# First stage with DMA transposes of x and k and with part of the convolution's input projection

**Profile.** How to read it: one execution, slowest core, us unless ns; L and a number is a source line. 1 busy time by engine, 2 the same in 40 slices (tenths; PEclk the granted TensorE clock), 3 DMA queues, 4 the chain that set the end, 5 groups by cost and what they waited for, 6 DMA issues and landing times.

```text
span 1112.9 us, 24102 instructions; the slowest of 8 cores (1105.1 to 1112.9 us)
## 1 busy us (share of the span) xinstructions
PE 996.4 (90%) x7406; PEld 528.6 (47%) x7406; DVE 533.5 (48%) x1010; ACT 579.1 (52%) x1129; POOL 433.8 (39%) x598
## 2 busy tenths in 40 slices
PE   0767569999999998697899979999999999999998
PEld 0444345555556666454555534444444444444443
DVE  4677851242242332436977722717171717171717
ACT  2677669999999998646645546020303030303030
POOL 6888850000060000035979856150515051505050
PEclk9998969999999998887989999999999999999999
DMA  7722000000030000013446590813131313121007
GB/s 125 158 81 77 1 2 2 2 2 2 2 40 2 2 2 2 2 29 48 92 95 128 124 159 17 125 28 46 31 47 29 45 32 46 30 44 33 1 10 294
DMA packets 53854, 56.70 MB, mean 51 GB/s; under 512 B 28770, under 2 KB 39266, under 8 KB 53732
## 3 DMA queue, kind: packets, MB, share of 16 engines
q0 software_dynamic: 18736, 23.56, 14.6%
q1 hardware_dynamic: 34996, 31.58, 11.0%
HBM read 64.02 MB, written 8.39 MB: 65 GB/s over the span
## 4 chain that ended last, share of the span: by engine, by line
PE 64%; DVE 16%; POOL 9%; issue 7%; DMA 2%; ACT 1%; DVEq 0%; POOLq 0%; ACTq 0%; SPq 0%
DVE s_BIG L1485 12%; PE p_ps_l L572 10%; PE p_ps_z L1454 9%; PE p_ps_o L647 6%; PE p_psX L585 5%; PE p_ps_y L1454 4%; PE p_ps_yo L1454 4%; PE p_ps_o L1016 3%; POOL s_xn L472 3%; PE p_ps_o L1115 2%; PE p_ps_o L1117 2%; PE p_ps_o L1470 2%; PE p_ps_st L1470 2%; PE p_psC L610 2%; PE p_psC L619 1%
## 5 line engine op out<-in xcount | busy, mean ns | idle before, releaser
L669 ACT ACTIVATE s_PT<-p_ps_l 128x512 bf16<-128x512 f32 x512 | 276.3, 609 | 16.5 <-PE p_ps_l L572 12.6
L572 PE MATMUL p_ps_l<-s_QT,s_BIG 96*128 96x512 bf16 x512 | 199.2, 390 | 6.6 <-ACT s_PT L669 4.8
L914 POOL TENSOR_TENSOR s_QT<-s_t 128x512 bf16<-128x512 bf16 x128 | 132.7, 1038 | 116.5 <-ACT s_t L908 111.9
L908 ACT ACTIVATE s_t<-p_ps_z 128x512 bf16<-128x512 f32 x64 | 38.1, 596 | 263.9 <-PE p_ps_z L1454 259.2
L647 PEld LDWEIGHTS p_ps_o<-s_Vt,s_PT 128*128 128x128 bf16 x2048 | 124.7, 98 | 94.4 <-issue 11.4
L647 PE MATMUL p_ps_o<-s_Vt,s_PT 128*128 128x65 bf16 x2048 | 148.0, 195 | 0.4 <-ACT s_PT L669 0.4
L1485 DVE SCALAR_TENSOR_TENSOR s_BIG<-p_ps_st,s_ss,s_BIG 128x512 f32<-128x512 f32 x64 | 47.9, 749 | 204.0 <-PE p_ps_st L1470 199.0
L835 POOL TENSOR_SCALAR s_ssa<-s_ssa 128x4 f32<-128x4 f32 x4 | 0.9, 229 | 282.3 <-DVE s_attn L765 282.3
L1485 DVE SCALAR_TENSOR_TENSOR s_BIG<-p_ps_o,s_ss,s_BIG 128x512 f32<-128x512 f32 x128 | 95.1, 749 | 11.3 <-PE p_ps_o L1470 0.5
L585 PE MATMUL p_psX<-s_hT,s_wB 128*128 128x512 bf16 x256 | 97.1, 379 | 2.5 <-DVE s_TAB L794 2.5
L1213 ACT ACTIVATE s_Et<-p_ps_z 128x512 bf16<-128x512 f32 x64 | 38.1, 597 | 47.7 <-PE p_ps_z L1099 47.4
(11 more groups left out here) (264 smaller groups left out, 1940.4 us busy)
## 6 DMA issues: line engine op xcount, KB each, us to landing
s_BIG<-x SPq DMA_DIRECT2D x16, 512.0 KB, 3.7
s_xt<-x SPq DMA_DIRECT2D x16, 512.0 KB, 4.9
out<-s_BIG SPq DMA_DIRECT2D x16, 512.0 KB, 3.3
s_QT<-w_up POOLq DMA_DIRECT2D x8, 512.0 KB, 8.6
s_QT<-w_dn POOLq DMA_DIRECT2D x8, 512.0 KB, 9.0
s_wup<-w_up POOLq DMA_DIRECT2D x4, 1024.0 KB, 10.0
s_wdn<-w_dn POOLq DMA_DIRECT2D x4, 1024.0 KB, 9.7
s_wB<-w_in POOLq DMA_DIRECT2D x8, 256.0 KB, 12.8
```

The lines of the kernel that those rows point to most:

```text
L572: T.matmul(ps_l[step % NPL][:], lhsT=KT[:, h, tk(kt)], rhs=QT[0:96, qc, h, :], start=True, stop=True).then_inc(p_L, 1)
L669: A.activation(PT[i % NPT][:], ps_l[i % NPL][:], AF.Exp, scale=1.0).then_inc(a_E, 1)
L908: A.activation(rl[iu % 2], psU[iu % 4][:], AF.Relu).then_inc(a_rl, 1)
L914: G.tensor_tensor(actT(iu % 4, iu // 4 % 4), rl[iu % 2], rl[iu % 2], ALU.mult).then_inc(g_act, 1)
```

**Old kernel.**

| what | value |
|---|---|
| time, median of 3 runs | 1115.61 us (1113.21 to 1116.28) |
| the profiled execution's own time | 1114.27 us |
| its span on the slowest core | 1112.9 us |
| busy over the span: TensorE, VectorE, ScalarE, GpSimd | 90%, 48%, 52%, 39% |
| first exponential of attention on ScalarE | 156.03 us |
| copy of q's last transposed tile on VectorE begins | 152.96 us |
| DMA transposes that the kernel has in a later stage | 2.5 and 2.8 us from issue to landing |
| x tile load in the first stage, 512 KB | 4.9 us from issue to landing |

**Task.**

```python
D_MODEL, SEQ, BATCH = 1024, 2048, 8
ATTN_HEADS, QK_NOPE_DIM, QK_ROPE_DIM, V_HEAD_DIM = 8, 64, 32, 64
# each core computes one of the 8 sequences
def hybrid_layer(x, ...):
    h = rms_norm(x, ln_mix_g)
    proj = h @ w_in                       # 1024 -> 1968 columns
    c_q, c_kv, k_pe, z, xbc, dt_raw = jnp.split(proj, split_idx, axis=-1)   # 256, 128, 32, 512, 1024, 16
    attn = mla_attention(c_q, c_kv, k_pe, ...)
    ssm = mamba2_mixer(z, xbc, dt_raw, ...)
    x = x + jnp.concatenate([rms_norm(attn, attn_out_norm_g), ssm], axis=-1) @ w_out
    hm = rms_norm(x, ln_mlp_g)
    return x + jnp.square(jax.nn.relu(hm @ w_mlp_up)) @ w_mlp_down

def mla_attention(c_q, c_kv, k_pe, ...):
    q = rms_norm(c_q) @ w_uq              # 8 heads x 96
    k_nope, v = split(rms_norm(c_kv) @ w_ukv)      # 8 heads x (64 + 64)
    k = concatenate([k_nope, k_pe for every head])
    q, k = rope(rms_norm(q)), rope(rms_norm(k))    # rope on the last 32
    return softmax(q @ k.T * 96 ** -0.5) @ v

def mamba2_mixer(z, xbc, dt_raw, ...):
    xbc = silu(conv5(xbc) + conv_b)       # centred depthwise convolution over the sequence, 1024 channels
    xs, bm, cm = split(xbc)               # 512, 256, 256: the scan's x, B and C
    y = ssd_scan(forward) + ssd_scan(backward) + d_skip * xs
    return grouped_rms_norm(y * silu(z))
```

**Patch.** k's transposes and those of normalised x leave TensorE (and the copies out of PSUM leave ScalarE and VectorE): the SP queue issues a DMA transpose for each. For this k's tile is padded from 96 to 128 columns a head. The upper half of `xn` is computed by ScalarE and the lower half by GpSimd. TensorE, from step 6 on, projects the scan's x, 4 groups of 128 channels x 4 blocks of 512 tokens, one of these 16 pieces a step; VectorE copies each out of PSUM and a DMA stores it to DRAM (`xraw`). The weights for that are loaded at step 1 and scaled on VectorE in steps 4 to 7. Attention's second list loses these 128 matmuls, takes the groups in turn (one projected beside attention, one loaded from DRAM), and gets an empty place after every three pieces. The two PSUM tiles of the convolution alternate in more groups.

```diff
 def sp1():
+    for step in range(NT + 7):
+        n = step - 7
+        if 0 <= n < 16:
+            q, g = divmod(n, 4)
+            Y.wait_ge(v_x1, n + 1)
+            Y.dma_start(out=xraw_d[g, :, q * 512:(q + 1) * 512], in_=xst[n % 2][:]).then_inc(d_xs[n % 2], 16)
+        t = step - 5
+        if 0 <= t < NT:
+            Y.wait_ge(v_Kn, t + 1)
+            Y.wait_ge(g_Kr, t + 1)
+            Y.dma_start_transpose(out=KT128[:, :, tk(t)], in_=Ktm[t % 2][:].rearrange("p h d -> p (h d)")).then_inc(d_KT[t % 2], 16)
+        t = step
+        if 0 <= t < NT:
+            Y.wait_ge(g_xn, t + 1)
+            Y.wait_ge(a_xn, t + 1)
+            Y.dma_start_transpose(out=hT[:, :, tk(t)], in_=xn[t % 2][:]).then_inc(d_hT[t % 2], 16)
...
 def pe1():
-    T.wait_ge(v_Kn, t + 1)
-    T.wait_ge(g_Kr, t + 1)
...
-    for h in range(8):
-        ins = T.transpose(ps_t2[0:96, tk(h)], Ktm[t % 2][:, h, :], ident_b[:])
...
-    for dc in range(8):
-        ins = T.transpose(ps_trh[:, tk(dc)], xn[t % 2][:, tk(dc)], ident_b[:])
...
+    n = step - 6
+    if 0 <= n < 16:
+        q, g = divmod(n, 4)
+        T.wait_ge(v_wBx, min(n, 3) + 1)
+        if n > 0:
+            T.wait_ge(v_x1, n)
+        for dc in range(8):
+            ins = T.matmul(ps_x1[:], lhsT=wB[:, dc, tk(g)], rhs=hT[:, dc, q * 512:(q + 1) * 512], start=dc == 0, stop=dc == 7)
+        ins.then_inc(p_x1, 1)
 def act1():
-    A.copy(KT[:, :, tk(t)], ps_t2[0:96, :].rearrange("p (h k) -> p h k", k=128)).then_inc(a_KT, 1)
+    A.mul(xn[t % 2][:, XH:D], xt[t % 3][:, XH:D], rx[:, t:t + 1]).then_inc(a_xn, 1)
 def dve1():
-    V.tensor_copy(hT[:, :, tk(t)], ps_trh[:].rearrange("p (c k) -> p c k", k=128)).then_inc(v_hT, 1)
+    V.tensor_copy(xst[n % 2][:], ps_x1[:]).then_inc(v_x1, 1)
+    g = step - 4
+    if 0 <= g < 4:
+        V.wait_ge(d_wBx, 16)
+        V.tensor_tensor(wB[:, :, tk(g)], wB[:, :, tk(g)], bc(pcol[:, C_LNMIX:C_LNMIX + 8], 128, 2, [128, 8, 128]), ALU.mult).then_inc(v_wBx, 1)
 def pool1():
-        if step == 4:
-            for dc in range(8):
-                G.dma_start(out=wB[:, dc, 0:1024], in_=w_in_d[dc * 128:(dc + 1) * 128, 928:1952]).then_inc(d_wB, 16)
-            G.dma_start(out=wB[:, :, 1024:1040], in_=w_in_d[:, 1952:1968].rearrange("(c p) n -> p c n", p=128)).then_inc(d_wB, 16)
+        if step == 1:
+            G.dma_start(out=wB[:, :, 0:512], in_=w_in_d[:, 928:1440].rearrange("(c p) n -> p c n", p=128)).then_inc(d_wBx, 16)
+        if step == 6:
+            G.dma_start(out=wB[:, :, 512:1040], in_=w_in_d[:, 1440:1968].rearrange("(c p) n -> p c n", p=128)).then_inc(d_wB, 16)
-            G.tensor_tensor(xn[t % 2][:], xt[t % 3][:], rx[:, t:t + 1].to_broadcast([128, D]), ALU.mult).then_inc(g_xn, 1)
+            G.tensor_tensor(xn[t % 2][:, 0:XH], xt[t % 3][:, 0:XH], rx[:, t:t + 1].to_broadcast([128, XH]), ALU.mult).then_inc(g_xn, 1)
 # attention
-CC = (4, 5, 6, 7, 0, 1, 2, 3)
+CC = (4, 0, 5, 1, 6, 2, 7, 3)
-        PACE += [("X", i, j, q) for q in range(8)] if i < 8 else []
-        PACE += [("C", i - 1, j, q) for q in range(6)] if i > 0 else []
+        work += [("X", i, j, q) for q in range(8)] if i < 8 and i % 2 == 0 else []
+        work += [("C", i - 1, j, q) for q in range(6)] if i > 0 else []
+    work += [("", 0, 0, 0)] * 3 if i == 0 else []
+PACE = []
+for w in range(0, len(work), 3):
+    PACE += work[w:w + 3] + [("", 0, 0, 0)]
 def act2():
+    if i == 0:
+        A.wait_ge(d_xs[0], 128)
+        A.wait_ge(d_xs[1], 128)
     A.activation(PT[i % NPT][:], ps_l[i % NPL][:], AF.Exp, scale=1.0).then_inc(a_E, 1)
 def sp2():
+    for i in range(1, 8, 2):
+        if i >= 2:
+            Y.wait_ge(p_c, 4 * (i - 1))
+        Y.dma_start(out=raw[i % 2][:, 2:S + 2], in_=xraw_d[CC[i]]).then_inc(d_raw, 16)
```

More of the change, by code:

```diff
@@ L87, in build_nc @@
         BIGb = BIG[:].bitcast(BF16)
-        KT = BIGb[0:96, 1].rearrange("p a b -> p (a b)").rearrange("p (h s) -> p h s", s=S)
+        KT128 = BIGb[:, 1].rearrange("p a b -> p (a b)").rearrange("p (h s) -> p h s", s=S)
+        KT = KT128[0:96]
         ident_f = BIG[:, 0, 15, 0:128]
@@ L127, in b_tm @@
             return QT[:, 2 + c // 8, 4 + c % 8 // 2, c % 2 * 256 + g * 128:c % 2 * 256 + (g + 1) * 128]
-        d_wB, v_wB = sem("d_wB"), sem("v_wB")
-        v_QT, a_KT, v_mixE = sem("v_QT"), sem("a_KT"), sem("v_mixE")
+        d_wBx, d_wB, v_wBx, v_wB = sem("d_wBx"), sem("d_wB"), sem("v_wBx"), sem("v_wB")
+        p_x1, v_x1, d_xs = sem("p_x1"), sem("v_x1"), [sem("d_xs0"), sem("d_xs1")]
+        v_QT, d_KT, v_mixE = sem("v_QT"), [sem("d_KT0"), sem("d_KT1")], sem("v_mixE")
         phS = ExitStack()
@@ L151, in build_nc @@
                 xt = [tab(2 * i, 2) for i in range(3)]
+                XH = 512
                 xn = [sb2(f"xn{i}", [128, D], BF16) for i in range(2)]
@@ L172, in build_nc @@
                 Qtm = [sb2(f"Qtm{i}", [128, 8, 96], BF16) for i in range(2)]
-                Ktm = [sb2(f"Ktm{i}", [128, 8, 96], BF16) for i in range(2)]
-                ps_trh = ps2("ps_trh", [128, D], BF16)
+                Ktm = [sb2(f"Ktm{i}", [128, 8, 128], BF16) for i in range(2)]
                 psA = ps2("psA", [128, 512])
@@ L180, in build_nc @@
                 ps_t2 = ps2("ps_t2", [128, 1024], BF16)
+                ps_x1 = ps2("ps_x1", [128, 512])
+                xst = [sb2(f"xst{i}", [128, 512], BF16) for i in range(2)]
                 v_rope, a_rope, g_tq, v_wA, v_wq = sem("v_rope"), sem("a_rope"), sem("g_tq"), sem("v_wA"), sem("v_wq")
                 d_wA, d_wq, d_x = sem("d_wA"), sem("d_wq"), [sem(f"d_x{i}") for i in range(3)]
-                a_ss, a_rx, v_rx, g_xn, p_trh, v_hT = sem("a_ss"), sem("a_rx"), sem("v_rx"), sem("g_xn"), sem("p_trh"), sem("v_hT")
+                a_ss, a_rx, v_rx, g_xn, a_xn, d_hT = sem("a_ss"), sem("a_rx"), sem("v_rx"), sem("g_xn"), sem("a_xn"), [sem("d_hT0"), sem("d_hT1")]
                 a_inv, v_r, g_eq, a_rq, v_gqk = sem("a_inv"), sem("v_r"), sem("g_eq"), sem("a_rq"), sem("v_gqk")
@@ L188, in build_nc @@
                 a_sk, a_sq, a_V, v_rk, v_rq, v_rqr = sem("a_sk"), sem("a_sq"), sem("a_V"), sem("v_rk"), sem("v_rq"), sem("v_rqr")
-                v_qn, v_Kn, g_Kr, g_Qr, p_Kt, p_Qt, g_ones = (sem("v_qn"), sem("v_Kn"), sem("g_Kr"), sem("g_Qr"), sem("p_Kt"),
-                                                              sem("p_Qt"), sem("g_ones"))
+                v_qn, v_Kn, g_Kr, g_Qr, p_Qt, g_ones = sem("v_qn"), sem("v_Kn"), sem("g_Kr"), sem("g_Qr"), sem("p_Qt"), sem("g_ones")
                 def sp1():
-                    for t in range(NT):
-                        if t >= 3:
-                            Y.wait_ge(g_xn, t - 2)
+                    for t in range(3):
                         Y.dma_start(out=xt[t % 3][:], in_=x_d[tk(t), :]).then_inc(d_x[t % 3], 16)
+                    for step in range(NT + 7):
[14 more added lines that the diff above has]
+                            Y.dma_start_transpose(out=hT[:, :, tk(t)], in_=xn[t % 2][:]).then_inc(d_hT[t % 2], 16)
+                        t = step + 3
+                        if t < NT:
+                            Y.dma_start(out=xt[t % 3][:], in_=x_d[tk(t), :]).then_inc(d_x[t % 3], 16)
                 def pool_set():
@@ L267, in pe1 @@
                         if 0 <= t < NT:
-                            T.wait_ge(v_hT, t + 1)
+                            T.wait_ge(d_hT[t % 2], 16 * (t // 2 + 1))
                             if t == 0:
@@ L326, in act1 @@
                             A.activation(scrq[:], psQ[:, 0:768], AF.Square, scale=96 ** -0.5).then_inc(a_sq, 1)
+                        t = step
+                        if 0 <= t < NT:
+                            A.wait_ge(v_rx, t + 1)
+                            if t >= 2:
+                                A.wait_ge(d_hT[t % 2], 16 * (t // 2))
+                            A.mul(xn[t % 2][:, XH:D], xt[t % 3][:, XH:D], rx[:, t:t + 1]).then_inc(a_xn, 1)
                         t = step - 3
@@ L359, in dve1 @@
                             V.wait_ge(v_gqk, 1)
-                            V.tensor_scalar(QT[0:96, t // 4, :, tk(t % 4)], ps_t[0:96, :].rearrange("p (h k) -> p h k", k=128), gqk[0:96, 0:1], None, ALU.mult).then_inc(v_QT, 1)
+                            V.tensor_scalar(QT[0:96, t // 4, :, tk(t % 4)], ps_t2[0:96, :].rearrange("p (h k) -> p h k", k=128), gqk[0:96, 0:1], None, ALU.mult).then_inc(v_QT, 1)
+                        n = step - 7
+                        if 0 <= n < 16:
+                            V.wait_ge(p_x1, n + 1)
+                            if n >= 2:
+                                V.wait_ge(d_xs[n % 2], 16 * (n // 2))
+                            V.tensor_copy(xst[n % 2][:], ps_x1[:]).then_inc(v_x1, 1)
                         t = step
@@ L419, in pool1 @@
                         G.memset(Vt[:, t, :, 64:65], 1.0).then_inc(g_ones, 1)
+                    for i in range(2):
+                        G.memset(Ktm[i][:, :, 96:128], 0.0).then_inc(g_ones, 1)
                     for step in range(NT + 7):
```

(74 more changed lines are left out.)

31 lines of the change are left out of this document (6 added, 25 removed).

**Outcome.** The edit saved 0.74% of the run time.

The kernel now takes 1107.51 us (median of 4 runs, 1105.56 to 1107.83) against 1115.87 us before: the ratio is 0.9926, with a 95% interval of 0.9912 to 0.9940. The profiled execution took 1105.56 us, and its slowest core spans 1104.5 us. The forecast was 1102.5 us in a range of 1091 to 1115 us. Times and ratios leave out executions in which the cores of one half of the chip ran at a lower granted clock and took some per cent longer.

A forecast was written before the change was run, and what follows sets the result against it. GpSimd was taken to limit the first stage's steady part and ScalarE to pace attention, with TensorE hard beside it. 1115.6 less 8 (first stage) less 5 (attention) was given as 1102.5 us, range 1091 to 1115 us.

The forecast's parts named there:

- ScalarE paces attention: Attention: ScalarE limits, TensorE hard beside it; removing 128 matmuls returns at most ScalarE's 15.0 us idle, 5 us expected.
- The strongest way to be slower: Attention: clock 0.83 for a fifth of 300 us costs ScalarE about 14 us; steps near 7.35 us; about 1124 us; slower 0.11.
- A steady step shrinks from 7.35 to 6.5 us: First stage: halving GpSimd's 1.89 us `xn` multiply saves 0.85 us in each of some 12 steady steps, 10 us.
- Issuing the weights in two DMAs: First stage: two weight DMAs instead of nine save GpSimd 2 to 3 us.
- The drain: First stage's drain steps: the new matmuls cost 2 us.
- the boundary: Between first stage and attention: ScalarE's first exponential waits for the last projection, its copy and store, about 3 us more.

**Why the prediction was right in its range and wrong in its parts.**

**Outcome and main cause.** The forecast was 13 us less (8 from the first stage, 5 from attention), with a range that holds the 8 us measured. But the first stage ended 16.6 us later and attention took 22.8 us less (these and the figures "on the median core" below are medians over the eight cores). That the sum came out in the range is luck: the first stage was 24.6 us worse than forecast and attention 17.8 us better, and these errors largely cancelled. The main cause of the gain is attention: TensorE's stream, not ScalarE, paced it, and the change takes 128 matmuls of 512 columns out of that stream and leaves every fourth place free. With attention's part of the change alone, on the old first stage, the kernel took 1092.7 us against 1116.4 us, 23.7 us less. The first stage of the change gave back about 15 of these.

**ScalarE paces attention, so at most its 15.0 us idle can come back, and likely 5.** This step failed, and most widely. Busy time on ScalarE hides lateness that is shorter than the overlap of two instructions. Before, 200 us held 343 exponentials, 0.583 us apart, at 184.62 us busy; in a stretch where TensorE has little else to do they run 0.508 us apart (118 in 60 us). The Trainium skill, page "Perfetto Trace Analysis", section "Identifying the Most-Contended Engine", calls occupancy a fair measure of how close ScalarE is to its limit. This trace differs, and the measurement decides: before the change ScalarE was 97% busy (48.32 of 50 us), and after it the engine did 364 exponentials in 200 us where it had done 343.

**The spacing, which the prediction did not weigh.** Attention took 308.9 us before and 286.1 us after. With the changed kernel's free places all moved to the end of the list it took 294.8 us: 14.1 us of the 22.8 came from pieces that are gone, 8.7 us from standing the free places apart. The new order of the groups, which that run keeps, showed no gain of its own: the first 355 iterations, nearly all with a piece beside them, took 209.7 us against 207.3 before. (As the first stage stayed 15 us late there, the kernel took 1116.8 us, no better than before.) With 112 of the same matmuls left out of the old kernel at their places, in runs of seven, attention took 305.3 us and the kernel 1111.2 us, only 5 us less. TensorE can run only three iterations ahead, the number of PSUM tiles for logits, and in these runs it waited 6.4 us for ScalarE between 200 and 400 us, where it had waited for nothing before; and in five of the eight places of a projection the exponentials had been 0.48 to 0.49 us apart already. So where the relief falls decides what it pays.

**The strongest way to be slower: the granted clock falls when TensorE has less to do, over a fifth of attention.** It did not happen. The clock stayed at 1.00 (2.4 GHz) from 200 to 400 us with the free places spread, and from 380 to 440 us with them in one run. The short fall near attention's end was there in each version on its slowest core: to 0.83 at 420 to 440 us before, 0.66 at 440 to 450 us after, 0.83 at 450 to 460 us with the free places in one run. The other half of this fear, steps held near 7.35 us by transposes queued behind weight loads, came true in part: a few transposes did wait, but the later steps fell to 6.92 us.

**A steady step shrinks from 7.35 to 6.5 us, 10 us in all.** It went to 6.92 us, and from the multiply that normalises tile 3 to that of the last tile the stage regained only about 4 us. GpSimd was relieved as forecast, and TensorE took 5.1 us a step (14.80 of 20 us) and not 6, but VectorE, forecast at 5.8 us a step, was busy 18.20 of 20 us, 6.3 us a step. The prediction put the scaling of the x weights on VectorE at nothing: the four steps that hold it, from tile 4 to 8, took 34.7 us on the median core against 29.4 before. Two of VectorE's sums of squares took 728 and 808 ns in the steady steps instead of 416 and 288, as they now fall on GpSimd's multiplies. With one of their inputs read from PSUM they took 407 and 282 ns and the step 6.52 us, though the kernel's time stayed where it was (ratio 0.9918 against 0.9926). The Trainium skill, "SBUF — State Buffer", section "SBUF: two separate sides", describes a port pair that VectorE and GpSimd share under an exclusive lock for the whole instruction, and which a VectorE instruction needs when both its inputs are in SBUF. These durations agree with it: the instruction behind the two, with both inputs in SBUF, went from 180 to 591 ns when they stopped waiting.

**Issuing the weights in two DMAs saves GpSimd 2 to 3 us.** The issue got cheaper, and the sum missed what the load does to the transposes, which used to be on TensorE. The first one landed in 13.3 us instead of some 2.9 us, and TensorE's first projection of the slowest core began at 38.51 us (27.75 us before). By tile 3 the stage was 9.2 us late. That start, though, is not what set the end of the stage. With the loads cut into 16 pieces tile 3 came 6 us earlier and the last tile at the same moment (129.4 against 129.5 us). Half of these 6 us were lost by tile 8, in steps in which VectorE also scales weights for over 1.5 us each, and half behind it, for which no run shows the cause. With the x weights loaded two steps later the first exponential came 3.8 us earlier and the kernel took 1105.0 us, 2.5 us less, which is hardly clear of noise.

**The drain loses 2 us, the boundary 3 us.** Both too small. From the last `xn` to the last copy into `QT` the stage lost 5.9 us (29.3 to 35.2), from there to the first exponential 5.6 us (3.1 to 8.7). With the 9.2 us lost by tile 3 and the 4 us regained these make up the 16.6 us. TensorE does the last projections in order with q's transposes, the last one took 3.31 us, part of it at half clock, and ScalarE waits for its copy and for a store of 2.85 us. With the DMA transposes kept, and projection, its stores and its early weights taken out again, the first exponential came at 158.3 us on the median core, against 173.4 with them and 156.8 before: so nearly all of the loss belongs to the projection and the transposes by themselves brought no gain (1119.1 us against 1116.4). One of them waited 19.9 us there for the weight load, so what they are worth without such a load stays open. How the projection's loss divides between drain, boundary and scaling is read from the traces and was not tried one by one.

**What to carry to other kernels.**

Read the pace of a pipelined engine from the distance between its instructions, and compare it with a stretch where nothing else holds it; a busy share near 1 does not show that it is the limit. What work taken off an in-order engine is worth depends on where the gap falls when only a shallow buffer lies behind the engine: here 112 matmuls out in runs of seven gave 3.6 us of attention, 128 out with all free places at the end 14.1 us, and the same with one free place in four 22.8 us. Before work is moved into a stage that has room on average, look at that stage's last steps and at who must wait for its last piece: here that end took half of what the move earned.

**What the runs showed that was not expected.**

- DMA transposes of 256 KB land in 2.9 us, but the ones that met a weight load of 1 to 2 MB took 12 to 20 us. In 128 KB pieces the same bytes lowered the worst case to 9.9 us and raised the median from 2.9 to 4.7 us.
- Freeing one input of two VectorE instructions from SBUF gave 0.8 us a step back to them and handed 0.4 us of it to the next instruction with both inputs in SBUF (591 ns for 32 columns, about 180 ns where it did not have to wait).
- With all free places at the end TensorE kept a granted clock of 1.00 from 380 to 440 us, in most of which it had, per iteration of 0.508 us, little besides one logits matmul of 512 columns and four matmuls of 65. From 450 to 460 us the clock was 0.83.
